# Moving pieces of VectorE background work between the merging and the recurrence of a gated DeltaNet head

**Profiler page.** One profiled execution on the slowest core, in us unless ns is written; L12 is line 12 of the kernel. 1 busy time (PEld: TensorE's weight loads), 2 busy tenths in 40 slices (PEclk: granted clock), 3 DMA queues, 4 the chain that ended last, 5 costly groups with the idle time before them and its releaser, 6 DMA issues. The chain is left out here.

```text
span 1477.5 us, 19136 instructions; the slowest of 8 cores (1464.6 to 1477.8 us)
## 1 busy us (share of the span) xinstructions
PE 1274.8 (86%) x7127; PEld 1091.0 (74%) x7127; DVE 854.2 (58%) x1716; ACT 593.5 (40%) x1397; POOL 270.9 (18%) x172
## 2 busy tenths in 40 slices
PE   2999999999999999994977869797988788886775
PEld 1788888888888888873846758677777777776655
DVE  5432255226522553245676887879787879797723
ACT  4344333443343334342234453636262534453322
POOL 1311112111211121103343321111111111111103
PEclk9999999999999999996979889999999989997778
DMA  7502211222113211214112221212121212121002
GB/s 205 87 29 60 58 43 38 42 58 54 41 29 72 59 31 42 45 44 136 57 58 52 56 74 32 69 33 68 33 59 42 54 33 68 33 69 26 11 29 86
DMA packets 75139, 81.77 MB, mean 55 GB/s; under 512 B 30848, under 2 KB 59656, under 8 KB 74792
## 3 DMA queue, kind: packets, MB, share of 16 engines
q1 hardware_dynamic: 75048, 80.55, 21.6%
HBM read 70.31 MB, written 10.22 MB: 55 GB/s over the span
## 5 line engine op out<-in xcount | busy, mean ns | idle before, releaser
L556 PE MATMUL bank<-h_hi,w_hi 128*128 128x512 f32 x672 | 275.7, 410 | 5.5 <-POOL w_lo L2087 5.5
L556 PE MATMUL bank<-h_hi,w_lo 128*128 128x512 f32 x672 | 265.5, 395 | 0.0
L556 PE MATMUL bank<-h_lo,w_hi 128*128 128x512 f32 x672 | 264.4, 393 | 0.0
L2087 POOL TENSOR_TENSOR w_lo<-w_raw,w_hi 128x1024 fp32r<-128x1024 f32 (+1 forms) x64 | 149.9, 2344 | 615.8 <-ACT w_hi L1728 615.8
L1168 DVE SCALAR_TENSOR_TENSOR arena<-bank,arena 128x384 f32<-128x384 f32 (+2 forms) x96 | 51.6, 538 | 250.7 <-PE bank L627 250.4
L556 PEld LDWEIGHTS bank<-h_hi,w_hi 128*128 128x128 f32 x672 | 128.0, 190 | 29.3 <-issue 6.2
L556 PEld LDWEIGHTS bank<-h_hi,w_lo 128*128 128x128 f32 x672 | 127.4, 190 | 28.1
L556 PEld LDWEIGHTS bank<-h_lo,w_hi 128*128 128x128 f32 x672 | 128.0, 190 | 22.8
L1728 ACT ACTIVATE w_hi<-w_raw 128x1024 fp32r<-128x1024 f32 (+1 forms) x88 | 89.9, 1025 | 73.0 <-PE bank L556 43.4
L1393 DVE SCALAR_TENSOR_TENSOR arena<-arena,conv_w 128x1024 f32<-128x1024 f32 (+1 forms) x96 | 108.0, 1125 | 2.9
L1765 ACT ACTIVATE arena<-bank 128x512 f32<-128x512 f32 (+1 forms) x96 | 50.3, 524 | 147.8 <-PE bank L639 147.4
(11 more groups left out here) (239 smaller groups left out, 2458.9 us busy)
## 6 DMA issues: line engine op xcount, KB each, us to landing
w_raw<-d_wA SPq DMA_DIRECT2D x40, 512.0 KB, 4.0
w_raw<-d_wB SPq DMA_DIRECT2D x40, 512.0 KB, 3.8
arena<-d_xT SPq DMA_DIRECT2D x16, 512.0 KB, 8.1
arena<-gate_rows SPq DMA_DIRECT2D x24, 256.0 KB, 6.5
arena<-xch SPq DMA_DIRECT2D x8, 528.0 KB, 4.6
xch<-arena SPq DMA_DIRECT2D x4, 528.0 KB, 7.0
xch<-arena SPq DMA_DIRECT2D x8, 264.0 KB, 5.6
arena<-bias_copies SPq DMA_DIRECT2D x16, 128.0 KB, 6.9
```

The lines of the kernel that those rows point to most:

```text
L556: mm = pe.matmul(ps_proj[n][:, :], wt, ht, start=(r == 0), stop=(r == per - 1))
L2087: pool.tensor_tensor(w_lo[:, b, 0:n], w_raw[:, b, 0:n], w_hi[:, b, 0:n].bitcast(F32), ALU.subtract).then_inc(w_lo_done, 1)
```

**Timings so far.**

| what | value |
|---|---|
| time, median of 3 runs | 1482.83 us |
| the profiled execution's own time | 1479.61 us |
| its span, slowest core | 1477.5 us |
| spans of the 8 cores | 1464.6 to 1477.8 us |
| TensorE matmul busy | 1274.8 us (86%) |
| VectorE busy | 854.2 us (58%) |
| ScalarE busy | 593.5 us (40%) |
| GpSimd busy | 270.9 us (18%) |
| share of the chain that ended last: TensorE, VectorE | 18%, 16% |

**Computes.**

```python
def gated_deltanet_mixer(h, w_in, conv_w, A_log, dt_bias, out_norm_w, w_out):
    proj = h @ w_in
    qkv = jax.nn.silu(centred_conv(proj[..., :3 * DN_WIDTH], conv_w))   # CONV_K = 5 taps
    ...
    o_fwd = chunk_gated_delta(q, k, v, beta[:, :, 0], g[:, :, 0])
    o_bwd = chunk_gated_delta(q[:, ::-1], k[:, ::-1], v[:, ::-1],
                              beta[:, ::-1, 1], g[:, ::-1, 1])[:, ::-1]
    o = o_fwd + o_bwd
    ...
    return o @ w_out

def chunk_gated_delta(q, k, v, beta, g):
    ...
    A = jnp.where(strict, jnp.einsum('bhncd,bhnsd->bhncs', kb, kc) * decay, 0.0)
    sol = lax.linalg.triangular_solve(A, rhs, left_side=True, lower=True, unit_diagonal=True)
    ...
    def step(state, xs):
        v_new = u_i - jnp.einsum('bhcd,bhde->bhce', w_i, state)
        out = jnp.einsum('bhcd,bhde->bhce', qd_i, state) + jnp.einsum('bhcs,bhse->bhce', qk_i, v_new)
        state = state * jnp.exp(gl_i)[..., None, None] + jnp.einsum('bhcd,bhce->bhde', kd_i, v_new)
        return state, out
    _, out = lax.scan(step, state0, xs)
```

**Modification.** On VectorE, for each head that prepares a next one: the values' first two taps go ahead of the first two additions of the second sums; the weight difference of `split(B0 + 4 * (h + 2) + 1, 1)` goes from behind them into step 1 of the recurrence; taps 2 and 3 go from between the last sums into step 0, tap 4 from step 0 into the start of step 1; and `token_factors` goes from ahead of the third last sum to behind it. No instruction is added or taken away, and no other engine's program changes.

```diff
--- before.py
+++ after.py
@@ -1503,12 +1503,10 @@
                             convolve(h + 1, 1)
                     if g == 1 and h:
                         gate_outputs(h - 1)
+                if more:
+                    convolve(h + 1, 2, 0, 2)
                 for g in range(2):
                     add_rows(g, second_made, 6, second_out)
-                if h and more:
-                    split(B0 + 4 * (h + 2) + 1, 1)
-                if more:
-                    convolve(h + 1, 2, 0, 2)
                 for g in range(UNIT_GROUPS):
                     dve.wait_ge(fin_made, G0 + (g + 1))
                     u = slice(4 * g, 4 * g + 4)
@@ -1526,11 +1524,8 @@
                     mv.then_inc(fin_out, 1)
                     if g == 0:
                         add_rows(2, second_made, 6, second_out)
-                    if more and g == 0:
-                        convolve(h + 1, 2, 2, 2)
-                    elif more and g == 1:
-                        token_factors(h + 1)
                 if more:
+                    token_factors(h + 1)
                     for half in range(2):
                         make_low(h + 1, half)
 
@@ -1538,8 +1533,12 @@
                 def background(i, part):
                     if not more:
                         return
-                    if i == 0 and part:
+                    if (i, part) == (0, 1):
+                        convolve(h + 1, 2, 2, 2)
+                    if (i, part) == (1, 0):
                         convolve(h + 1, 2, 4, 1)
+                    if h and (i, part) == (1, 1):
+                        split(B0 + 4 * (h + 2) + 1, 1)
                     if more > 1:
                         for step, which in SPLIT_STEPS:
                             if (step, 0) == (i, part):
```

**Forecast.** VectorE was taken to set the end up to make_low, then TensorE's fill; 7 heads times 2.3 us gave 16 us, plus 1 us for TensorE's shorter standstill, with nearly nothing given back: 1466 us, range 1456 to 1476.

**Outcome.** Change in run time: +2.9%.

The changed kernel takes 1523.65 us (median of 4 runs, 1521.01 to 1526.52) against 1482.09 us for the kernel before beside it: a ratio of 1.0288, 95% interval 1.0259 to 1.0318. It is slower by 42 us. Its profiled span is 1524.7 us. In the kernel before the slowest core took 1477.8 us (core 5, to which all its rows belong; its page is that of core 4, 1477.5 us). The times of the experiments further down are medians of all their runs, some of which fell into a slower state of the chip, while the ratios leave those runs out, so what an edit is worth is taken from the ratios.

What follows compares the result with a forecast made beforehand.

Steps and rivals of the forecast that it cites:

- 0.04 for slower: Late in the recurrence, pushed VectorE work delays states: a head loses 3.0 us against 2.3 gained, about 1488 us; chance 0.04.
- The step that failed: Recurrence, step 1: the moved weight difference delays a right-hand side by 0.6 us, covered by TensorE's fill work.
- The step on head 6: Head 6, without fills: the blocks' DMA round trip, starting at the end of make_low, hides the taps.
- The gain in the merging: Second sums to make_low: 5.8 us of VectorE work removed, 2.3 us saved per head, limited by TensorE's key products.
- Taps in the recurrence: Step 0's second tap (1.3 us) falls into 1.43 us of idle time, the last tap into 3.84 us.
- The clock: Before the recurrence: TensorE's shorter standstill helps its slow 512-column matmuls of the first fill; 1 us for all of it.

**Why the prediction was wrong.**

The forecast was 1466 us in a range of 1456 to 1476, and 0.04 for slower; the time was 1523.65 us.

- **The main cause, which the forecast didn't have.** The weight difference that was moved into step 1 of the recurrence frees a weight buffer, and the sync engine waits for it before it issues the next weight load. In that engine's program the load stands ahead of the store of the blocks, the small triangular blocks that `make_low` leaves and that go through memory and back before the next head's substitution can start. So in head 4 the store left 10.6 us after make_low instead of at once, VectorE stood 8.31 us before the substitution, and TensorE 6.96 us, as the right-hand side of step 2 stood behind the substitution on VectorE. Over the whole kernel the substitution waited 51.7 us for this DMA, where it had waited 2.7. With this difference alone moved in the kernel before, it took 1530.68 us against 1481.48; with it alone put back in the changed kernel, 1468.99 us; and with the load issued behind the blocks and VectorE untouched, 1467.88 us. The same later load in the kernel before changed nothing (1.0006 of the time).

- **The step that failed** was "the weight difference in step 1 delays a right-hand side by 0.6 us, for which TensorE still has fill work. So nearly nothing is given back." It priced the instruction as 1.22 us of VectorE time. That price was about right: with the load issued behind the blocks and the difference still in step 1, the right-hand side of step 2 came 2.25 us after the states of step 1 (1198.60 to 1200.85), where it was 1.82 us in the kernel before (1202.30 to 1204.12), 0.4 us later, and the kernel was no slower than with the difference put back. In the changed kernel it was 10.67 us (1227.38 to 1238.05). What was not priced is who waits for the instruction. Only an engine that uses the result (TensorE's fill) was looked at, not the sync engine, which waits in order to reuse the buffer and has other transfers to issue behind that. In the sum "nearly nothing" stood for what measured 8 us in each of six heads.

- **The step on head 6** said that the blocks' round trip starts at the end of make_low and hides the taps. In six of the seven heads that prepare a next one, head 6 among them, the trip no longer started there; in head 6 the substitution waited 8.22 us. That the kernel before issued the store at make_low's end (1194.69 us in head 4) was true only as long as nothing in front of it waited longer.

- **The gain in the merging** was forecast as 2.3 us a head, limited by TensorE's key products and not by the 5.8 us of VectorE work taken away. This held: from the second addition of the second sums to the end of make_low it was 12.6 us before, and 10.1 with the difference put back in the changed kernel (2.5 less), where VectorE still waited 1.81 us for TensorE. A whole head became 2.0 us shorter on the slowest core (74.9 instead of 76.9 us), and 2.2 us in the mean of the eight cores (74.1 instead of 76.3). The kernel took 0.9903 of the time, 14 us less, where 16 were forecast.

- **Taps in the recurrence.** Two taps in step 0 and one in step 1 were to fall into idle time. They did: with the difference put back, the right-hand side of step 1 came 2.90 us after the states of step 0 (1189.28 to 1192.18), against 3.10 before (1194.58 to 1197.68), and VectorE still waited 2.26 us for the states of step 1.

- **The clock.** I had forecast a small bonus from TensorE's shorter pause ahead of the recurrence. No run shows a dependable one. In the first head, where no difference is moved, the changed kernel took 71.5 us instead of 76.2 from one make_low to the next, with a granted clock of 1.00 in that window instead of 0.93; but this was one core, and its eight cores took 71.4 to 76.2 us, against 74.6 to 79.9 before. Over the next five heads its clock was 0.85 instead of 0.93. Only a part of that goes with the holes. With the difference alone moved, which makes the same holes, it was 0.90. The profiled execution of the changed kernel had besides, on every core, a stretch of some 150 us in which, taken in slices of 15 us, the clock was never above 0.81 (on the core shown, 0.81 from 1242 to 1302 us), which no other profiled run has; why is open. Its mean clock was 0.907 to 0.917, and it was the slowest of the four, the other three taking 1521.01 to 1525.84 us.

How much of the loss is standing still and how much is slower matmuls can be read from windows over the same five heads: stretch, us, busy us of each engine (TensorE first), then granted clock, DMA share, GB/s. The kernel before:

```profile
961.10:1345.70 384.60, 326.32 (x2020) 285.99 (x2020) 305.16 (x717) 175.84 (x435) 46.73 (x50) 0.93 0.20 49
```

The changed kernel, the first head and the five after it:

```profile
888.70:960.20 71.50, 60.92 (x406) 53.04 (x404) 60.68 (x144) 35.09 (x88) 9.13 (x10) 1.00 0.22 45
...
960.20:1386.80 426.60, 343.92 (x2021) 303.49 (x2020) 308.68 (x715) 175.80 (x436) 45.49 (x50) 0.85 0.18 44
```

The kernel before with the difference alone moved:

```profile
960.90:1387.90 427.00, 332.69 (x2020) 291.55 (x2020) 306.24 (x717) 175.76 (x435) 47.66 (x50) 0.90 0.19 44
```

In the last one the five heads take 42.4 us more than before, of which TensorE is busy 6.4 us longer and idle 36.0 us longer. In the changed kernel they take 42.0 us more, 17.6 busy and 24.4 idle. So the greater part is TensorE standing still, and the rest is the same matmuls at a lower clock. With the difference put back in the changed kernel, or with the load issued behind the blocks, the whole loss is gone.

VectorE's in-order run is what carries the late DMA to TensorE. The Trainium skill, TensorE: Matmul & The Clock Gate, section "Architectural detail: the array is 16× 32×32, not 1× 128×128", states that VectorE's queue is strictly first in, first out. The trace of the changed kernel agrees: the right-hand side of step 2 ran at 1238.05 us, only after the substitution's first products that had waited 8.31 us.

The Trainium skill, DMA: Bandwidth & Descriptors, section "Rules for kernel authors", advises to issue a DMA early and to wait on its semaphore late. Here the order of issue decided as well: a load that needs a late buffer, issued early, held a store back by 10.6 us, and issuing it later cost nothing (1.0006 of the time in the kernel before).

**What to carry to other kernels.**

Before an instruction is moved, list every semaphore that it increments and everybody who waits for it, those who only want a buffer back too; for a queue that issues transfers, read on in its program, since all that stands behind the wait is late as well. An early wait in a queue's program costs nothing until its releaser moves behind the transfer that follows: keep transfers on the critical path ahead of prefetches whose buffers come free late. And ask whether the place that an instruction leaves is still on the path: with the taps moved and the difference in its old place, VectorE still idled 1.81 us at the next product that it had to wait for.

**What was not expected of the hardware.**

The round trip of the blocks took longer once it ran beside the weight load issued just ahead of it. In head 4 of the kernel before, the lanes' load was issued 3.37 us after the first store (1194.69 to 1198.06), in the changed kernel 4.53 us after (1229.61 to 1234.14). In the run with the load behind the blocks it was 3.38 us again (1190.47 to 1193.85). With the difference alone moved, where the weight load is again just ahead, it was 4.82 us (1235.30 to 1240.12). The other heads agree: in these two runs it was 4.53 to 5.13 us in all six heads with the late weight load, and 3.36 in their first head, which has none. So the trip is 1.2 to 1.8 us longer with a 512 KB transfer in front. By the changed kernel's page such a load takes 3.7 us from its issue until it has landed, so it was still under way when the blocks were stored. That this transfer is the cause was seen only by that coincidence and not isolated.
